# The RWKV gate's columns projected in a sweep of their own between the two passes of a hybrid mixer

### What does this kernel compute?

```python
u = rms_norm(x, norm_gain) * (1 + scale) + shift       # scale, shift, gate from silu(c) @ w_ada
proj = u @ w_in          # columns: pool v | pool gate | r | k | v | wd | ad | rg  (512 each, wd and ad 64)
y_pool = multiscale_pool(proj[pool v]) * silu(proj[pool gate])
# RWKV-7 on r|k|v|wd|ad after token shift, heads of 64, delta-rule state:
#   S_t = S_{t-1} diag(w_t) + (S_{t-1} a_t) b_t^T + v_t k_t^T ;  y_t = S_t r_t
y_rwkv = (group_norm(y) * lnx_w + lnx_b + bonus) * silu(proj[rg])
h = x + gate * (concat([y_pool, y_rwkv]) @ w_out)
out = rms_norm(h, final_gain)                          # x: (1, 4096, 1024) float32
```

### Which lines change?

The four gate tiles leave the second pass's groups, which are now low-rank, k, r, v (26 pieces a block). Between the passes a sweep goes over the 8 blocks of 512 tokens again: it loads the transposed input from DRAM, projects the gate columns in two Strassen pairs a block, applies the SiLU and stores the gate to DRAM; the second pass loads 128 tokens of it a block. Two pieces leave each of the inverse's steps 2 and 3, one leaves the place behind the first output, and three leave the end. On ScalarE and VectorE the r group is taken later, new and taken keys change places, and the tanh is made from Ln and Exp. The last output products of the first pass come before the sweep, and the second pass's first projection after it. The decays move to a tile with a leading one in each chunk, signs are folded into a mask and into R; in the first pass GpSimd forms the weight sums, and the sum for the output gate is made before the last pair of the second block.

```diff
-HEAD_DVE = 9
+HEAD_DVE = 3
...
+                for m in range(1, NS):
+                    sp.wait_ge(mm_ps.sem, swept_at(mm_ps, GP * m - 1, 7))
+                    if m + 1 < NS:
+                        load_xs(m + 1)
+                    else:
+                        first_loads()
+                    if m in (2, 3, 4):
+                        load_w2(m - 2)
+                    store_gate(m - 1)
+                sp.wait_ge(mm_ps.sem, swept_at(mm_ps, GP * NS - 1, 7))
+                load_w2(3)
+                sp.dma_start(wo2[:, :, :], w_out_v[:, PT:, :]).then_inc(wo2_in, 16)
+                sp.wait_ge(sum_ready.sem, swept_at(sum_ready, GP * NS - 1, 7))
+                sp.dma_start(fgain[:, :], A["final_gain"].rearrange("(a n) -> a n", a=1).partition_broadcast(P)).then_inc(small_in, 16)
+                store_gate(NS - 1)
...
+                def sweep_pair(i):
+
+                    m, w = divmod(i, GP)
+                    b, g = swept(i)
+                    low, high, t = xs[m % 2][:, 0:KH], xs[m % 2][:, KH:], tss[m % 2]
+
+                    def free(k):
+                        s.wait(sum_ready, 7 * (g - 1) + k)
+
+                    if w == 0:
+                        pe.wait_ge(xs_in[m % 2], 16 * J1 * (m // 2 + 1))
+                        if m == 0:
+                            pe.wait_ge(ws_in, 32 * GP)
+                            pe.wait_ge(a22_ok, 2)
+                            pe.wait_ge(wsum_ok, 8)
+                        s.block(N1 + m)
+                        s.wait(t_ready, 3)
+                    s.block(b)
+                    s.wait(p1_ready, g)
+                    product(w, 0, A11, low[:, :, 0:TH])
+                    free(U2)
+                    product(w, 1, S2, t[:, 1])
+                    free(C22)
+                    product(w, 2, S1, t[:, 0])
+                    product(w, 3, S3, t[:, 2])
+                    free(C11)
+                    product(w, 4, A12, high[:, :, 0:TH])
+                    if w == 0:
+                        s.block(N1 + m)
+                        s.wait(t_ready, 4)
+                        s.block(b)
+                    free(C21)
+                    product(w, 5, A22, t[:, 3])
+                    free(C12)
+                    if i == 0:
+                        pe.wait_ge(h_ready.sem, h_ready.at(N1 - 1, 2 * J1))
+                    product(w, 6, S4, high[:, :, TH:])
...
                 project(N1 - 1)
                 for i in range(2 * J1):
                     out_unit(N1 - 2, i)
-                meanwhile()
                 for i in range(2 * J1):
                     out_unit(N1 - 1, i, ahead=False)
+                for i in range(GP * NS):
+                    sweep_pair(i)
+                meanwhile()
 
             def scalar(act):
...
+                def sweep_exp(i):
+                    act.wait_ge(sum_ready.sem, swept_at(sum_ready, i, C12))
+                    nc.scalar.activation(gate_of(gs[i // GP % 2], i), gate_of(gcs, i), ACT.Exp, scale=-1.0).then_inc(gx_ready.sem, 1)
+
+                def sweep_sigmoid(i):
+
+                    of = gate_of(gs[i // GP % 2], i)
+                    act.wait_ge(gclamp_ready.sem, swept_at(gclamp_ready, i, 1))
+                    nc.scalar.activation(of, of, ACT.Ln, bias=1.0).then_inc(gln_own.sem, 1)
+                    act.wait_ge(gln_own.sem, swept_at(gln_own, i, 1))
+                    nc.scalar.activation(of, of, ACT.Exp, scale=-1.0).then_inc(gsig_ready.sem, 1)
+
+                act.wait_ge(raw_s_in, 16)
+                act.wait_ge(mm_ps.sem, mm_ps.at(N1 - 1, 7 * PT))
+                nc.scalar.activation(w1[:, 0:GP, A22], raw_s[:, KH:].rearrange("p k (g c) -> p g k c", g=GP), ACT.Copy).then_inc(a22_ok, 1)
+                for i in range(GP * NS):
+                    take_p1(*swept(i))
+                    if i:
+                        sweep_sigmoid(i - 1)
+                    if i >= 2 * GP and i % GP == 0:
+                        act.wait_ge(g_stored[i // GP % 2], 16 * J1 * (i // GP // 2))
+                    sweep_exp(i)
+                sweep_sigmoid(GP * NS - 1)
...
+                for i in range(GP * NS):
+                    m, w = divmod(i, GP)
+                    b, g = swept(i)
+                    ahead = w == GP - 1 and m + 1 < NS
+
+                    def into(step):
+                        combine(b, g, step, gcs[:, w], gcs[:, GP + w])
+
+                    into(U2)
+                    if i:
+                        sweep_clamp(i - 1)
+                    if ahead:
+                        sweep_sum(m + 1, 0)
+                    into(V2)
+                    into(U3)
+                    if ahead:
+                        sweep_sum(m + 1, 1)
+                    into(C22)
+                    into(C11)
+                    if i:
+                        sweep_gates(i - 1)
+                    if ahead:
+                        sweep_sum(m + 1, 2)
+                    into(C21)
+                    into(C12)
+                    if ahead:
+                        sweep_sum(m + 1, 3)
+                sweep_clamp(GP * NS - 1)
+                sweep_gates(GP * NS - 1)
+                meanwhile()
...
-            GROUPS = [(12, 1, 0), (0, 4, 1), (4, 4, 0), (8, 4, 1), (13, 4, 0)]
+            GROUPS = [(LORA_AT, 1, 0), (4, 4, 1), (0, 4, 0), (8, 4, 1)]
...
+                def load_gate(n):
+                    let_through(sp, sp_gate)
+                    sp.dma_start(rgate[:, :, :], rows_of(gt_dram, n)).then_inc(rgate_in, 16)
+
                 def run(n, first, ahead, par):
                     if ahead == 2:
                         load_xT(n + 2, par)
                     if not first:
+                        sp.wait_ge(y2_ready.sem, y2_ready.at(n - 1, 1))
+                        load_gate(n)
...
                         step(i)
-                        fill(3 if i < LV else 2)
                         if i in (2, 3):
                             other(i - 2)
+                            fill(1)
+                        else:
+                            fill(3 if i < LV else 2)
                     step(STEPS - 1)
...
                     fill(2, halves=True)
                     state_and_output(0, first)
-                    fill(2, halves=True)
+                    fill(1, halves=True)
...
+                def sigmoid_tanh():
+
+                    hd.wait(tclamp_ready, 1)
+                    hd(nc.scalar.activation(th[0:LORA, :], th[0:LORA, :], ACT.Ln, bias=1.0), t_own)
+                    hd(nc.scalar.activation(th[0:LORA, :], th[0:LORA, :], ACT.Exp, scale=-1.0), ts_ready)
+
+                def key_factor():
+                    hd.wait(sig_ready, 2)
+                    for p in range(NP):
+                        hd(nc.scalar.activation(k2[:, p], sig[:, 1, p], ACT.Identity, scale=v("k_a", p), bias=oka[:, p:p + 1]),
+                           kmul_ready, hold=False)
 
...
                     take_step(1)
-                    if not first:
-                        pv.wait(y2_ready, 1)
-                    s(nc.scalar.activation(rgate[:, :, :], rg[:, :, :], ACT.Exp, scale=-1.0), erg_ready)
+                    if ahead:
+                        sigmoid_tanh()
                     take_step(2)
                     if ahead:
                         take_group(n + 1, 1)
                     take_step(3)
-                    s.wait(gclamp_ready, 1)
-                    s(nc.scalar.activation(rgate[:, :, :], rgate[:, :, :], ACT.Ln, bias=1.0), gln_own)
-                    s(nc.scalar.activation(rgate[:, :, :], rgate[:, :, :], ACT.Exp, scale=-1.0), gsig_ready)
                     take_step(4)
                     take_step(5)
                     if not first:
                         residual_norm(n - 1)
-                    if ahead:
-                        take_group(n + 1, 2)
                     if ahead:
                         exp_low_rank(0)
                     take_u(0)
                     take_y(0)
                     if ahead:
                         sigmoid(1)
+                        take_group(n + 1, 2)
                         key_scale()
                     take_u(1)
                     if ahead:
                         decays()
+                        key_factor()
                         take_group(n + 1, 3)
                     take_y(1)
                     s(nc.scalar.activation(rs[:, :, :], Y[:, :, :], ACT.Square), ysq_ready)
                     if ahead:
-                        s.wait(rgate_ready, 1)
-                        take_group(n + 1, 4)
                         hd.end("act head")
...
                     factor(0)
                     if not first:
-                        group_gate()
+                        group_gate(n - 1)
                     if ahead:
                         shift(n + 1, 0)
+                        tanh_clamp()
                     factor(1)
+                    factor(2)
                     if ahead:
                         tanh()
-                    factor(2)
```

(175 more changed lines are left out.)

222 lines of the change are left out of this document (112 added, 110 removed).

### Where does the old version spend its time?

How to read it: one execution, slowest core, us unless ns; L and a number is a source line. 1 busy time by engine, 2 the same in 40 slices (tenths; PEclk the granted TensorE clock), 3 DMA queues, 4 the chain that set the end, 5 groups by cost and what they waited for, 6 DMA issues and landing times.

```text
span 2580.4 us, 73686 instructions
## 1 busy us (share of the span) xinstructions
PE 2489.7 (96%) x30485; PEld 2054.8 (80%) x30485; DVE 1657.4 (64%) x3459; ACT 1147.4 (44%) x2539; POOL 415.3 (16%) x565
## 2 busy tenths in 40 slices
PE   4999999999999999999999999999999999999995
PEld 4777666777768888888888888888888888888883
DVE  4563344334357777777777777767777777777774
ACT  4332223331124555454455554544555445455552
POOL 1410111110111111111111111211111112111110
PEclk7999999999999999999999999999999999999997
DMA  6613321334510010000001010000110000001000
GB/s 236 208 63 130 130 98 56 114 122 172 187 50 10 35 35 33 28 26 26 26 26 43 26 35 26 26 26 26 35 35 28 33 26 26 26 26 43 26 19 25
DMA packets 72618, 152.91 MB, mean 59 GB/s; under 512 B 3801, under 2 KB 38190, under 8 KB 71342
## 3 DMA queue, kind: packets, MB, share of 16 engines
q1 hardware_dynamic: 68878, 141.62, 15.6%
q10 hardware_dynamic: 3488, 7.34, 0.8%
HBM read 98.61 MB, written 50.33 MB: 58 GB/s over the span
## 4 chain that ended last, share of the span: by engine, by line
PE 85%; DVE 9%; issue 3%; ACT 1%; DMA 1%; SPq 0%; DVEq 0%; ACTq 0%
PE banks L1183 21%; PE banks L383 15%; PE banks L1164 14%; PE banks L1218 9%; PE banks L459 9%; PE banks L1238 7%; DVE SM L1830 2%; PE banks L1281 1%; PE banks L1294 1%; PE banks L1194 1%; PE banks L1348 1%; PE banks L1270 1%; DMA gc<-in_w_ada 1%; PE banks L1302 1%; PE banks L1303 1%
## 5 line engine op out<-in xcount | busy, mean ns | idle before, releaser
L1183 PE MATMUL banks<-xT,wts 128*128 128x128 f32 x5232 | 633.7, 279 | 0.0
L1183 PEld LDWEIGHTS banks<-xT,wts 128*128 128x128 f32 x5232 | 598.2, 192 | 30.9 <-issue 27.1
L1493 ACT ACTIVATE LX<-banks 128x512 f32<-128x512 f32 (+1 forms) x384 | 185.0, 524 | 643.4 <-DVE WT L1774 437.3
L1164 PE MATMUL banks<-xT,wts 128*64 128x128 f32 x6944 | 420.1, 274 | 0.0
L1164 PEld LDWEIGHTS banks<-xT,wts 128*64 128x64 f32 x6944 | 380.2, 137 | 6.3
L1610 POOL TENSOR_TENSOR BK<-k,egi 64x512 f32<-64x512 f32 x64 | 96.0, 1500 | 930.4 <-ACT egi L1462 889.4
L1218 PE MATMUL banks<-wo,Y 128*128 128x512 f32 x512 | 233.8, 600 | 4.7 <-DVE Y L1734 4.7
L383 PE MATMUL banks<-ts,wts 128*128 128x256 f32 x1024 | 233.3, 381 | 0.0
L1774 DVE TENSOR_TENSOR WT<-banks,level_mask 128x256 f32<-128x256 f32 x256 | 102.6, 422 | 194.8 <-PE banks L1238 186.8
L459 PE MATMUL banks<-wo,yc 128*128 128x512 f32 x512 | 224.1, 596 | 0.0
L383 PEld LDWEIGHTS banks<-ts,wts 128*128 128x128 f32 x1024 | 195.9, 191 | 27.5 <-DVE fgain L845 0.5
(11 more groups left out here) (193 smaller groups left out, 3649.1 us busy)
## 6 DMA issues: line engine op xcount, KB each, us to landing
wo<-in_x SPq DMA_DIRECT2D x8, 2048.0 KB, 9.4
xt_dram<-xT SPq DMA_DIRECT2D x32, 512.0 KB, 8.6
xr<-in_x SPq DMA_DIRECT2D x32, 512.0 KB, 5.7
h_dram<-xr SPq DMA_DIRECT2D x32, 512.0 KB, 2.7
xT<-xt_dram SPq DMA_DIRECT2D x32, 512.0 KB, 3.3
gate_row<-h_dram SPq DMA_DIRECT2D x32, 512.0 KB, 3.4
out<-gate_row SPq DMA_DIRECT2D x32, 512.0 KB, 2.6
wts<-in_w_in SPq DMA_DIRECT2D x4, 2048.0 KB, 7.9
```

What stands on the lines that cost most here:

```text
L1164: last = nc.tensor.matmul(o[half(c)], lhsT[:, half(c)], rhs, start=start, stop=stop)
L1183: last = (by_halves if halves else nc.tensor.matmul)(bank[b][:, q * P:(q + 1) * P], w2_tile(k, t0 + q), xT[par][:, k, :], start=(k == 0), ...
L1493: s(nc.scalar.activation(to, of, ACT.Copy), lx_ready, hold=False)
```

### How long did it take before?

| | |
|---|---|
| median of 3 runs | 2580.8 us (2577.49 to 2581.97) |
| the profiled execution | 2582.14 us, span 2580.4 us, granted clock 0.984 |
| TensorE matmul (PE) | 2489.7 us busy, 96% |
| VectorE (DVE) | 1657.4 us, 64% |
| ScalarE (ACT) | 1147.4 us, 44% |
| GpSimd (POOL) | 415.3 us, 16% |
| chain that ended last | PE 85%, DVE 9%, issue 3% |

### What did the forecast say?

TensorE was taken to bound the second pass, busy 595.28 of 600 us. From 2580.8 us, plus 207 for the sweep, minus 50 for the blocks, plus 13 for the head, came about 2750 us, range 2670 to 2790.

### Faster or slower?

The edit cost 10.1% of the run time.

The changed kernel took 2839.9 us (median of 4 runs, 2838.5 to 2841.1) against 2580.6 us before: ratio 1.1007, 95% interval [1.0988, 1.1026]. It is slower, as forecast, but by 259 us and not by 170; the time lies 50 us above the range.

A forecast was written before the change was run, and what follows sets the result against it.

The forecast's parts named there:

- The sweep costs 207 us: Sweep between the passes: 448 added products of 256 columns, half the first pass's 896, add 207 us of TensorE time.
- Four pieces leave the inverse's steps 2 and 3 and save 3.6 us: Second pass, inverse's steps 2 and 3: output products still cover the waits without four pieces, saving 3.6 us a block.
- Four pieces leave the end of the block, where R comes 2.3 us later and LA some 2 us later, so a block gains 3.6 - 2 = 1.6 us: Second pass, block end: R waits behind shift 2, LA slips 2 us; net gain 1.6 us a block, 50 us over 31.
- The third stall that was argued for: Second pass, block end: after stalls before the second solve and the variance, TensorE stands still again until LA; no separate size.
- The head between the passes costs 13 us net: Between the passes: the head, no longer under output products, costs about 20 us, less 7 us of shorter projection.
- The way to the other side: Second pass: reordered head keeps up with TensorE, each block loses 7.3 us, 233 in all; about 2568 us; chance of faster 0.08.

### Why was the prediction right in its direction and wrong in its size?

The main cause of the outcome: the sweep costs 194 us of TensorE time, and the second pass gives nothing back for it. A block of 128 tokens took 56.95 us before and takes 58.04 us now, although eight projection pieces of about 0.9 us each left it. The four pieces that stood in the inverse's steps saved 3.6 us a block. Those at the end of a block had been cover for the recurrence's dependent chain: with the old order kept and six end pieces left out (three gate tiles not projected), a block took 57.73 us in the mean of one run, and 56.8 to 57.1 us, as before, where TensorE kept its full clock. Without them the new order and the clock lost in the gaps cost 4.7 us a block.

In what follows R is the VectorE copy that releases a block's second triangular solve on TensorE, and LA the VectorE product at the block's end that releases the Gram products.

- **The sweep costs 207 us.** It took 194.1. The 207 was half of two sums of busy time over the first pass's products. In the sweep such sums come to 204.9 us over three groups of products, in a stretch in which TensorE was busy for 193.5, so they count some time twice. The term was 13 us too large.
- **Four pieces leave the inverse's steps 2 and 3 and save 3.6 us.** Right: from the first step to the last a block went from 25.53 us to 21.94.
- **Four pieces leave the end of the block, where R comes 2.3 us later and LA some 2 us later, so a block gains 3.6 - 2 = 1.6 us.** This is the step that failed: LA comes 3.9 us later and the work behind it takes 0.8 us more, together 4.7 in place of 2, and a block loses 1.1 us. The mechanism held as far as it went. Counted from the inverse's last step R comes 2.5 us later, behind the shift and the take of the r group, and TensorE stalls 2.94 us before the second solve and 2.16 us before the variance. What the prediction put at nothing is the clock behind these stalls: TensorE is granted half of it (0.50 and 0.55 in windows of 2 us), so that two pieces take 3.21 us instead of 1.97 and the variance 1.97 instead of 1.08. With constant products put into the two stalls, so that TensorE did not stand still, the kernel took 2772.2 us and a block 55.88: LA came 2.3 us later, near the 2 forecast, and a block gained 1.1 us, near the 1.6. So the lost clock is 2.2 us in each of 31 blocks, 68 of the 90 us by which the kernel is slower than forecast. The third stall that was argued for, until LA, hardly showed (at most 0.3 us), since the slowed products last until LA is there.
- **The start of the loss is R's place.** With the R copy moved ahead of the r group's shift, and nothing else, the kernel took 2730.5 us and a block 54.51: the stall before the solve and the slow work behind it go, together 3.5 us a block. With R ahead and the remaining stalls filled the kernel took 2711.0 us and a block 53.91, 3.0 less than before the change. That is a little less than the 3.6 saved in the inverse's steps, so the four pieces taken from the end brought nothing even then.
- **The head between the passes costs 13 us net.** It cost 24.9, and the last output products 3.9 more. TensorE waits 21.87 us for the head and the output weights, near the 20 put down; the 10.25 us in which the projection stops for the last gate's store were not in the sum.
- **The way to the other side: each block saves its whole 7.3 us, and the kernel takes 2568 us.** It did not come in any run. With what the sweep, the head and the two ends cost here (194.1 + 24.9 + 3.9 - 1.4 + 4.6 = 226 us), each of 31 blocks would have to save 7.3 us only to be even with before; the best run came to 3.0.

What stays open: how much of the 24.9 us of the head could be covered was not tried, nor was another order of the groups that does not put v last. Which part of the new order brings the half microsecond or so by which LA is still late with R put ahead was not tested either.

### What carries over to other kernels?

Where a fully busy engine interleaves independent pieces with a dependent chain, first find out what the pieces cost: leave them out and look at the time of the loop, before paying for the same work elsewhere. A piece in a place where another engine's chain ends as late as the piece itself costs nothing there, as the six end pieces showed, and moving it into a stage of its own turns it into full cost. And when TensorE gains gaps, put down a price for the work behind each gap at half the clock, and not nothing: here gaps of 2.2 and 2.9 us cost 2.2 us a block in this way. A single copy queued behind a late arrival can open such a gap.

### What did the runs show of the hardware that was not expected?

- Stalls of 2.94 and 2.16 us, in a loop that otherwise keeps TensorE busy, were followed by a lower granted clock: behind the 2.94 us stall in all 31 blocks (a mean of 0.50 to 0.77 over the 2 us from the start of the work behind it), behind the 2.16 us stall in 22 of 31 (0.50 to 0.72). In the other nine the work behind it ran at 1.00. In one block of the kernel before with six pieces left out, the work behind a 2.30 us stall ran at full speed (the variance in 1.08 us), and that behind the next, of 1.98 us, did not (Gram products in 3.61 us). So the length of the stall alone did not decide it.
- Products of constants that nobody reads, put into stalls of 2.94 and 2.16 us, made the whole kernel 68 us faster (2839.9 to 2772.2).
